# A decoder step in split fp32 on one core: each product's remainder last, and the orders of head, state, gelu and layer boundary changed

**Profiler page.** One profiled execution on the slowest core, in us unless ns is written; L12 is line 12 of the kernel. 1 busy time (PEld: TensorE's weight loads), 2 busy tenths in 40 slices (PEclk: granted clock), 3 DMA queues, 4 the chain that ended last, 5 costly groups with the idle time before them and its releaser, 6 DMA issues. The chain is left out here.

```text
span 440.0 us, 8223 instructions
## 1 busy us (share of the span) xinstructions
PE 374.0 (85%) x3114; PEld 321.9 (73%) x3114; DVE 314.4 (71%) x692; ACT 200.2 (45%) x431; POOL 90.6 (21%) x97
## 2 busy tenths in 40 slices
PE   3995599977999889589889777999979996989993
PEld 2443399777988857569588666999977986868993
DVE  1588397599799843996878955346599667966763
ACT  3743364342453134535633456346534336754342
POOL 4400000000000879940099700000000000000220
PEclk9978979995999967969999969999999998999998
DMA  8799739990969848613599053390998069622303
GB/s 259 230 361 299 171 66 376 170 201 13 279 211 162 283 74 238 215 48 97 151 325 196 0 173 88 94 155 7 274 155 220 3 128 343 144 78 65 97 0 121
DMA packets 124869, 72.27 MB, mean 164 GB/s; under 512 B 63129, under 2 KB 111349, under 8 KB 124734
## 3 DMA queue, kind: packets, MB, share of 16 engines
q1 hardware_dynamic: 112462, 65.74, 56.6%
q10 hardware_dynamic: 12368, 6.00, 5.6%
HBM read 64.74 MB, written 6.59 MB: 162 GB/s over the span
## 5 line engine op out<-in xcount | busy, mean ns | idle before, releaser
L658 PE MATMUL bank<-h_hi,w_hi 128*128 128x320 f32 x448 | 146.5, 327 | 30.8 <-DVE w_lo L1607 17.8
L658 PE MATMUL bank<-h_lo,w_hi 128*128 128x320 f32 x448 | 141.8, 317 | 0.0
L658 PE MATMUL bank<-h_hi,w_lo 128*128 128x320 f32 x448 | 141.6, 316 | 0.0
L658 PEld LDWEIGHTS bank<-h_hi,w_hi 128*128 128x128 f32 x448 | 87.3, 195 | 40.7 <-DVE w_lo L1607 21.2
L658 PEld LDWEIGHTS bank<-h_lo,w_hi 128*128 128x128 f32 x448 | 87.5, 195 | 0.2
L658 PEld LDWEIGHTS bank<-h_hi,w_lo 128*128 128x128 f32 x448 | 87.2, 195 | 0.0
L1607 DVE TENSOR_TENSOR w_lo<-raw,w_hi 128x1024 fp32r<-128x1024 f32 x50 | 66.8, 1336 | 28.4 <-ACT w_hi L1203 28.1
L1203 ACT ACTIVATE w_hi<-raw 128x1024 fp32r<-128x1024 f32 x50 | 52.6, 1053 | 37.9 <-PE bank L658 27.3
L2181 POOL TENSOR_TENSOR ga<-xT,fing 128x320 f32<-128x320 f32 x4 | 3.8, 951 | 162.2 <-DVE xT L2053 162.2
L1376 ACT ACTIVATE R<-R,sm 128x128 f32<-128x128 f32 (+2 forms) x40 | 17.6, 441 | 24.5 <-DVE sm L1933 21.9
L2118 POOL TENSOR_TENSOR pt<-Bsb,coef 128x256 f32<-128x256 f32 x2 | 1.5, 750 | 124.9 <-DVE R L1901 124.8
(11 more groups left out here) (295 smaller groups left out, 678.6 us busy)
## 6 DMA issues: line engine op xcount, KB each, us to landing
R<-in_w_ada SPq DMA_DIRECT2D x32, 512.0 KB, 6.3
raw<-in_w_in SPq DMA_DIRECT2D x32, 256.0 KB, 5.9
raw<-in_w_ada SPq DMA_DIRECT2D x14, 512.0 KB, 6.4
raw<-in_w_in SPq DMA_DIRECT2D x14, 512.0 KB, 5.5
raw<-in_w_out SPq DMA_DIRECT2D x32, 128.0 KB, 3.1
raw<-in_w_out SPq DMA_DIRECT2D x16, 256.0 KB, 4.5
R<-in_w_in SPq DMA_DIRECT2D x4, 512.0 KB, 7.2
raw<-in_w_glu SPq DMA_DIRECT2D x4, 512.0 KB, 7.4
```

The source lines that it names most:

```text
L658: return nc.tensor.matmul(out_, lhsT, rhs, start=start, stop=stop, skip_group_check=free)
```

**Old kernel.**

- median of 3 runs: 443.73 us (442.2 to 446.54)
- the profiled execution: 441.92 us, span 440.0 us
- mean granted TensorE clock: 0.93
- PE busy: 374.0 us, 85%
- DVE busy: 314.4 us, 71%
- ACT busy: 200.2 us, 45%
- POOL busy: 90.6 us, 21%

**Computes.**

```
for l in range(2):
    mod = silu(c) @ w_ada + b_ada;  shift, scale, gate = split(mod, 3)
    h = rms_norm(x, norm_g) * (1 + scale) + shift
    q, k, v, za, u, zs = split(h @ w_in)            # 512, 128, 128, 512, 512, 512 columns
    q, k = rope_partial(q), rope_partial(k)
    ya = windowed attention with sinks(q, k, v)     # 8 query heads, 2 key heads; samples use a cache
    ys, state = s5_branch(u, state, ...)            # complex diagonal recurrence, 32 groups of 64 states
    #   y = gelu(C h + d u);  y = y * sigmoid(y @ w_glu + b_glu)
    x = x + gate * (concat(ya * silu(za), ys * silu(zs)) @ w_out)
y = rms_norm(x, final_g)
```

**Modification.**

- **Remainder last.** `project`, glu and out issue the two products with w_hi for all tiles, and then the product with w_lo for all. TensorE waits for the rounded half before the former and for the remainder only before the latter. A new count, `hi_used`, is raised after the products with w_hi, and `hi_part` waits for it; `lo_part` takes over the wait for the whole unit. For out0 and out1 the tiles 4 to 7 come first, both with w_hi and then both with w_lo, then tiles 0 to 3 of each.
- **Head of layer 0.** ss12 to ss15 stand ahead of u0 and u1; these run together over tiles 0 to 3 and one after the other over tiles 4 to 7. ScalarE takes chunk 2 out before it makes h.
- **State stage.** VectorE makes the first quarter of the carriers after `outputs_summed`, the other three behind `modulation_of(1, 0)`. In layer 0 TensorE makes K0 ahead of za0, and ScalarE copies it ahead of its gate. `modulation_of(1, 1)` stands inside the recurrence.
- **Skewing in layer 0.** ScalarE issues eight of the sixteen transfers after the rounded half of za2, SP the other eight behind the load of zs0.
- **Gelu.** ScalarE no longer stores the states (SP does, behind the cached values at zs3), and takes the gate of zs0 before any further exponential; the exponentials of the second block are made by head. VectorE adds d·u before the gate of zs0, and its modulations 4 and (next layer) 2 and its second normalisation stand later; modulation 5 stands behind the first two gated products.
- **Boundary.** WB0 and WB1 of layer 1 are turned after out7, WB2 and WB3 after rms, WB4 and WB5 after rb, WB6 and WB7 after u1.

```diff
-SKEW_AT = (["zs1"] * T,
+SKEW_AT = ([None] * (T // 2) + ["zs0"] * (T // 2),
            ["za1", "za1", "za2", "za2", "za3", "za3", "zs0", "zs0"])
...
-                {"rms": (0, 1, 2, 3), "u1": (4, 5), "q1": (6,), "q2": (7,)})
+                {"out7": (0, 1), "rms": (2, 3), "rb": (4, 5), "u1": (6, 7)})
...
-        jobs += [(l, "rms"), (l, "rb")]
         if l == 0:
+            jobs += [(l, "rms"), (l, "rb")]
             jobs += [(0, f"at{x}") for x in range(4)] + [(0, f"CT{n}") for n in range(4)]
-        jobs += [(l, x) for x in ("WB0", "WB1", "WB2", "WB3", "WB4", "WB5", "rope0", "WB6", "rope1", "WB7", "h0",
-                                  "rope2")]
+            jobs += [(l, x) for x in ("WB0", "WB1", "WB2", "WB3", "WB4", "WB5", "rope0", "WB6", "rope1", "WB7", "h0",
+                                      "rope2")]
+        else:
+            jobs += [(l, x) for x in ("WB0", "WB1", "rms", "WB2", "WB3", "rb", "WB4", "WB5", "WB6", "WB7", "rope0",
+                                      "rope1", "h0", "rope2")]
...
-            def split_passes(out_, unit, k, cols, rhs_k, first, last):
-                s = DENSE.index(unit) % HL
-                hi, lo = w_hi[:, s, cols], w_lo[:, s, cols]
-                mm(out_, hi, h_hi[:, rhs_k, :], first, False)
-                mm(out_, hi, h_lo[:, rhs_k, :], False, False)
-                return mm(out_, lo, h_hi[:, rhs_k, :], False, last)
+            def hi_passes(out_, unit, k, cols, rhs_k, first):
+                w = w_hi[:, DENSE.index(unit) % HL, cols]
+                mm(out_, w, h_hi[:, rhs_k, :], first, False)
+                return mm(out_, w, h_lo[:, rhs_k, :], False, False)
+            def lo_pass(out_, unit, k, cols, rhs_k, last):
+                return mm(out_, w_lo[:, DENSE.index(unit) % HL, cols], h_hi[:, rhs_k, :], False, last)
             def project(l, job):
-                pe.wait_ge(used_of(l, job), uses_at(l, job))
+                o = proj.bank(l, job)[:, 0:TOK]
+                pe.wait_ge(hi_done, l * len(DENSE) + DENSE.index(job) + 1)
                 pe.wait_ge(*proj.room(l, job))
                 for k in range(KT):
-                    ins = split_passes(proj.bank(l, job)[:, 0:TOK], job, k, slice(k * P, (k + 1) * P), k,
-                                       k == 0, k == KT - 1)
+                    ins = hi_passes(o, job, k, slice(k * P, (k + 1) * P), k, k == 0)
+                ins.then_inc(hi_used, 1)
+                pe.wait_ge(used_of(l, job), uses_at(l, job))
+                for k in range(KT):
+                    ins = lo_pass(o, job, k, slice(k * P, (k + 1) * P), k, k == KT - 1)
                 ins.then_inc(proj.filled(l, job), 1)
-            def project_two(l, jobs, tiles):
-                first = tiles[0] == 0
-                for job, k in [(job, k) for k in tiles for job in jobs] if first else \
+            def project_two(l, jobs, tiles, together):
+                for job, k in [(job, k) for k in tiles for job in jobs] if together else \
                         [(job, k) for job in jobs for k in tiles]:
                     if k == 0:
                         pe.wait_ge(used_of(l, job), uses_at(l, job))
                         pe.wait_ge(*proj.room(l, job))
-                    if first or job == jobs[0]:
+                    if together or job == jobs[0]:
                         pe.wait_ge(h_ready, l * KT + k + 1)
-                    ins = split_passes(proj.bank(l, job)[:, 0:TOK], job, k, slice(k * P, (k + 1) * P), k,
-                                       k == 0, k == KT - 1)
+                    o, cols = proj.bank(l, job)[:, 0:TOK], slice(k * P, (k + 1) * P)
+                    ins = hi_passes(o, job, k, cols, k, k == 0)
+                    if k == KT - 1:
+                        ins.then_inc(hi_used, 1)
+                    ins = lo_pass(o, job, k, cols, k, k == KT - 1)
                     if k == KT - 1:
                         ins.then_inc(proj.filled(l, job), 1)
...
-                    project_two(0, ("u0", "u1"), range(4))
                     for m in range(12, 16):
                         modulation(0, f"ss{m}")
                         if m == 13:
                             turn_modulation(0, 2)
+                    project_two(0, ("u0", "u1"), range(2), True)
                     turn_modulation(0, 3)
-                    project_two(0, ("u0", "u1"), range(4, KT))
+                    project_two(0, ("u0", "u1"), range(2, 4), True)
+                    project_two(0, ("u0", "u1"), range(4, KT), False)
                     turn_inputs_C()
                     turn_sinks()
                 else:
+                    for n in TURNED_AFTER[l]["out7"]:
+                        turn_B(l, n)
                     sum_squares(l, "rms", l + 1)
-                    spread_root(l)
                     for n in TURNED_AFTER[l]["rms"]:
                         turn_B(l, n)
-                    project_two(l, ("u0", "u1"), range(KT))
+                    spread_root(l)
+                    for n in TURNED_AFTER[l]["rb"]:
+                        turn_B(l, n)
+                    project_two(l, ("u0", "u1"), range(KT), True)
                 for n in TURNED_AFTER[l].get("u1", ()):
...
+                if l == 0:
+                    kernels()
                 project(l, "za0")
                 modulations(l, "za0")
-                if l == 0:
-                    kernels()
                 project(l, "za1")
...
+                    pe.wait_ge(used_of(l, unit), uses_at(l, unit))
+                    for k in range(MT):
+                        c0 = k * 2 * P + (m % 2) * P
+                        ins = lo_pass(o, unit, k, slice(c0, c0 + P), MT + k, k == MT - 1)
                     ins.then_inc(proj.filled(l, f"glu{m}"), 1)
...
                 for m in range(2):
-                    project_out(m, range(MT, KT), True, False)
+                    out_hi(m, range(MT, KT))
                 for m in range(2):
-                    project_out(m, range(MT), False, True)
+                    out_lo(m, range(MT, KT))
+                for m in range(2):
+                    out_hi(m, range(MT))
+                    out_lo(m, range(MT))
                 for m in range(2, 8):
-                    project_out(m, range(KT), True, True)
+                    project(l, f"out{m}")
...
                 if n >= HL or l:
-                    before, old = (l, DENSE[n - HL]) if n >= HL else (l - 1, DENSE[n - HL])
-                    if old.startswith("glu"):
-                        act.wait_ge(*proj.ready(before, f"glu{2 * int(old[3:]) + 1}"))
-                    else:
-                        act.wait_ge(*proj.ready(before, old))
+                    act.wait_ge(hi_used, l * len(DENSE) + n - HL + 1)
...
                     fn(ez[:, n % 2, :], proj.bank(l, job)[:, 0:TOK], ACT.Tanh, scale=0.5).then_inc(gate_tanh, 1)
                 own = slice(l, l + 1)
+                if l == 0:
+                    kernel_rows()
                 for m in range(2):
                     gate(m, f"za{m}")
                     if m == 0 and l + 1 < DEPTH:
                         modulation_rows(l + 1, 1)
                     hi_part(l, 12 + m)
-                    if (l, m) == (0, 0):
-                        kernel_rows()
+                    if m == 0:
+                        act.wait_ge(zeros_set, 4)
+                        act.wait_ge(*work.taken(l, "K0"))
+                        for s in range(SKEW_AT[l].count(None)):
+                            for h in range(2):
+                                act.dma_start(Toep[s * GC:(s + 1) * GC, h::2, s * GC:P],
+                                              Ksb[h * GC:(h + 1) * GC, :, 0:P - s * GC]).then_inc(skew_in, 16)
                 act.wait_ge(*work.ready(l, "ktok"))
                 step.add(fn(ktok[:, 0, :], work.bank(l, "ktok")[:, 0:P], ACT.Copy))
                 fn(ktok[0:NS, 1, :], work.bank(l, "ktok")[0:NS, P:2 * P], ACT.Copy).then_inc(work.emptied(l, "ktok"), 1)
...
-                exponentials(1)
                 gate(4, "zs0")
                 hi_part(l, 16)
+                gelu_square(0)
+                gelu_square(1)
+                exponentials(1, (0,))
+                gelu_tanh(0)
+                gelu_tanh(1)
+                gate(5, "zs1")
+                hi_part(l, 17)
                 if l + 1 < DEPTH:
                     act.wait_ge(state_stored, (l + 1) * 64)
                     modulation_rows(l + 1, 2)
-                gelu_square(0)
-                gelu_square(1)
-                exponentials(2)
-                gate(5, "zs1")
-                hi_part(l, 17)
-                gelu_tanh(0)
-                gelu_tanh(1)
                 gelu_square(2)
                 gelu_square(3)
+                exponentials(1, (1,))
+                gelu_tanh(2)
+                gelu_tanh(3)
                 gate(6, "zs2")
                 hi_part(l, 18)
-                gelu_tanh(2)
-                gelu_tanh(3)
+                exponentials(2)
                 gate(7, "zs3")
```

(19 more changed lines are left out.)

90 lines of the change are left out of this document (54 added, 36 removed).

**Estimate beforehand.** TensorE, busy 374.0 of 440.0 us, was taken as the bound, its waits coming mostly from VectorE. Terms 4.3 + 1.2 - 2.4 + 3.8 + 1.8 + 1.2 + 3.3 + 0.2 = 13.4 us gave a 430 us median, range 422 to 440.

**After the run.** The kernel now needs 2.8% less time.

| | before | after |
|---|---|---|
| median | 443.5 us (4 runs beside it) | 431.52 us (4 runs, 428.87 to 433.55) |
| profiled execution | 441.9, span 440.0 | 430.09, span 428.3 |
| mean granted clock | 0.93 | 0.945 |

The ratio is 0.9715, 95% interval 0.9663 to 0.9768. 430 had been forecast, from 422 to 440. The total is right within 1.6 us; what has to be found out is whether its terms were. Executions over 1.5% above the fastest of their kernel are left out of all ratios, and the traces of experiments 5, 7 and 12 are of such slow executions, so that only the stretches named are read from them.

The account below looks back on a forecast made before the run.

Parts of the forecast that it names:

- Head, 4.3: Start of layer 0: ss12 to ss15 first lets the fourth modulation start sooner; 4.3 us won, bounds 1.5 and 6.
- Middle of layer 0, +1.2: Layer 0's state stage: carriers, skewing split and modulation_of(1, 1) moved; 1.2 us won in sum.
- K0's products before za0 stand beside idle time: Layer 0's state stage: making K0 ahead of za0 was costed at nothing.
- Gelu, 3.0 and -1.4, and 2 each for glu: Gelu and softmax: layer 0 wins 3.0 us, layer 1 loses 1.4, glu's fallen clock costs 2 per layer; sum -2.4.
- its two cases: Layer 0's gelu: 4.0 us won if y is back when VectorE is free, 0.9 if 3.1 us later; 3.0 taken.
- After glu, 3.8: Behind glu: modulation 5 after the gated products removes the copies' lateness, 1.9 us per layer; 3.8, bounds 2 and 4.
- Remainder-last: out 1.8 and 1.2, u2 1.3, q2 0.2: Waits for remainders go: out wins 1.8 us in layer 0 and 1.2 in layer 1, u2 1.3, q2 0.2.
- Boundary, the rest of 3.3: Between layers: turns of B inside waits and moved copies; 3.3 us in sum with u2's 1.3, bounds 1.5 and 4.
- the stall goes: Layer 0: TensorE's unexplained 2.49 us stall vanishes and glu's charges are nothing; total 20 us, 424; chance 0.2.
- VectorE keeps it: Whole kernel: early starts only move waits, head's loads land late; some 6 us won, 438; chance 0.2.
- Remainder-last does nothing: Whole kernel: the rounded half comes so late that TensorE waits as long; 435; chance 0.07.
- the skewing rival: Layer 0: eight slow skewing issues hold ScalarE 28.6 us, ahead of VectorE's silu(1); slower, 452; chance 0.08.

Follow-up runs that it names:

- experiments 5: Changed kernel with all sixteen skewing transfers of layer 0 issued by SP again: 431.37 us, ratio 0.9709.
- experiment 7: Changed kernel with modulation 5 ahead of the gated products again, in both layers: 437.63 us, ratio 0.9826.
- experiment 12: Changed kernel with SP holding the four loads for modulation (1, 2) back until y0 is filled: 432.65 us, ratio 0.9747.
- experiment 6: Changed kernel with K0's products and ScalarE's four copies behind za0 and its rounded half again: 434.35 us, ratio 0.9790.
- experiment 3: Changed kernel with the old gelu order in layer 1 alone, state stores staying with SP: 426.09 us, ratio 0.9618.
- experiment 1: Changed kernel with remainder-last undone, order of products and all else as changed: 434.66 us, ratio 0.9794.
- experiment 10: Changed kernel with the old boundary, all turns of B behind the spread root: 432.27 us, ratio 0.9743.
- Experiment 2: Kernel before the change with remainder-last alone added, all else as before: 443.17 us, ratio 0.9985.

**Why the prediction was right, step by step.**

**Head, 4.3.** Right in kind, too small: 5.7 in the trace, 7.6 to 9.0 when undone. The price that decides was right: ss15's load landed at 41.36, for 41.3. One term of the count was off by 1.1 us: four products followed ss15's landing and not eight. "Finishing u0 before u1" was no gain of the change, since `project_two` of the kernel before did that over tiles 4 to 7 too; the microsecond written beside it came from the count and from the clock.

**Middle of layer 0, +1.2.** Wrong in sign, -1.8. The waits behind ScalarE's issues were foreseen and their size too (1.95 for 1.5). The start of the recurrence was forecast 1.2 us sooner and came 1.9 sooner. What failed is "K0's products before za0 stand beside idle time": with K0 ahead ScalarE's table load of 1.28 us comes behind za0 instead of beside the wait for it, and VectorE waits 0.58 and 1.12 us for the gate and the next half, which the sum did not have. That the recurrence got longer is no accident of one trace: in the kernel after and the eight experiments that leave this stage alone it takes 30.6 to 32.5 us, in the two kernels with the old order 27.0. Undoing the K0 move showed the other side (experiment 6): the products and the issues cannot be costed apart. The kernel without both moves was not run beside the other changes, and why the table load waits for za0 in one order and not in the other no row says.

**Gelu, 3.0 and -1.4, and 2 each for glu.** Layer 1 right (-2.0 in the trace; experiment 3 puts it and glu at 4.3 in all, where 3.4 had been charged). Layer 0 gave 0.8 by the start of glu instead of 3.0: of its two cases the second came, y landing 3.3 us after VectorE was free. The clock charge was right at the first matmuls (0.61 each) but not in size: from the start of glu to out0, which holds it and the 1.9 of the copies, layer 0 gained 1.2 and layer 1 1.4, so that by these traces it cost about 0.6, not 2.

**After glu, 3.8.** Right, by a wait of 1.90 us that comes back in each layer (experiment 7).

**Remainder-last: out 1.8 and 1.2, u2 1.3, q2 0.2.** 3.5 in all for 4.5 (experiment 1). In layer 0 the squares of the boundary, on ScalarE behind VectorE's residual, took back what out had won: TensorE ended out7 11.8 us ahead and then waited 4.36 us for them, 9.7 ahead. So out and boundary of layer 0 gave 3.0 us in the table for 5.1: the step "of which VectorE passes on 1.8" gave 0.5.

**Boundary, the rest of 3.3.** 1.5 for 2.0 (experiment 10), from the traces alone.

**The rival "the stall goes"** was given 0.2 and came true where it was put: no stall, and a clock of 1.00 where it had been 0.50. The kernel after, then experiment 1:

```profile
150.00:160.00 10.00, 9.34 (x135) 7.21 (x122) 6.92 (x10) 4.02 (x18) 8.49 (x13) 1.00 0.43 70
160.00:170.00 10.00, 8.00 (x57) 6.13 (x56) 6.53 (x11) 4.29 (x12) 9.53 (x13) 1.00 0.84 255
330.00:340.00 10.00, 10.00 (x297) 9.62 (x300) 5.88 (x10) 3.95 (x20) 0.00 (x0) 0.85 0.01 3
...
150.00:160.00 10.00, 8.26 (x84) 5.57 (x69) 4.66 (x5) 4.07 (x19) 9.22 (x15) 0.66 0.42 68
160.00:170.00 10.00, 10.00 (x63) 7.79 (x58) 8.70 (x16) 2.15 (x5) 9.45 (x13) 0.66 0.76 232
```

TensorE won 7.7 us between the y products (lead 2.1) and zs0 (9.8): 1.1 ahead of the local products, most of it the wait for modulation (1, 1)'s bank that the prediction counts in the middle (0.89 us before), 2.4 by the stall and 4.2 behind it, where the clock had been 0.50 for 13.7 us. The stall and that clock are two things, which the rival takes as one. Experiment 1 has no stall, and the clock was 0.50 for 13.7 us from 153.1 on, behind a wait of 1.74 us for ScalarE's copy of y; zs0 started at 162.96 instead of 158.06. Experiment 2 has the stall, 2.71 us, and the clock fell for 3.4 us only. VectorE passed on 3.3 where 2.8 had been said, but the returned y and ScalarE took most of that back before glu, and the lower clock in layer 1 (0.85 in its row) 1.4. The reason of the stall was open in the prediction and is the late loads (experiment 12); that of the clock stays open. So the number 430 stood on errors that met, the largest of them 3.3 us not counted here and 3.0 too many in the middle.

"VectorE keeps it" is refuted for the whole; for remainder-last alone the median agrees with it and the stretches of the trace do not (experiment 2). "Remainder-last does nothing" is refuted by experiment 1, the skewing rival by 0.92 us an issue where it needed 2.5.

**What to carry to other kernels.**

A sum of terms that comes out right proves no term: compare the leads at shared points, and undo the parts one at a time. When an order is moved for an engine that waits, ask of every instruction that is now in front of another engine's input (here exponentials ahead of a tanh, transfers ahead of a gate), and fill the wait it used to have with that work instead. Two edits on the same queue have to be costed together. To find what an edit of one microsecond gives, look for a stretch that other variants leave steady, as the 119.9 to 120.6 us of experiment 10; the end of the kernel is not such a place.
